# Two MLP down projections by a seven-product scheme, in two passes of two token tiles

## The diff under test

The four quarters of a step are: two halves of the hidden features, two halves of the output columns. Two token tiles, two feature chunks of each half and two column halves make a 2 by 2 product of blocks, which is now done by seven products of sums of blocks (a11, a12, s4, s2, s1, s3, a22) where eight were done. A slot holds 4 chunks by all 1024 columns, so that a pass over the weights has eight steps; there is a pass for tiles 0 and 1 and a pass for tiles 2 and 3, each with seven PSUM banks, and the weights are loaded in both. The sums of activations are made by VectorE in a small buffer, two steps deep; the sums of weights are made in place in the slot, after the products that read the plain quarters. A bank is added to x at the end of a pass, into one to four blocks of x. The host stores w_down so that a slot is contiguous for each partition. The order of transposes, moves, norms and of the projection after the second MLP is adapted.

```diff
@@ -142,9 +142,9 @@
         blocks(t["w_up"][l])
-        for c in range(0, D, BANK):
-            for k in range(0, FF // P, KD):
-                add(t["w_down"][l], c, c + BANK, k, k + KD)
+        for _ in range(2):
+            for j in range(FF // P // 4):
+                out.append((t["w_down"][l, j].rearrange("p (k n) -> p k n", k=4), 4, D))
...
+class Folded:
+    BANK_OF = {"a11": 0, "a12": 1, "s4": 2, "s2": 3, "s1": 4, "s3": 5, "a22": 6}
+    ADDS = {"a11": ((0, 0), (0, 1), (1, 0), (1, 1)), "a12": ((0, 0),), "s4": ((0, 1),), "s2": ((0, 1), (1, 1), (1, 0)),
+            "s1": ((0, 1), (1, 1)), "s3": ((1, 1), (1, 0)), "a22": ((1, 0),)}
+    EARLY, LATE, LAST = ("a11", "a12", "s4"), ("s1", "s3", "s2", "a22"), ("s2", "s1", "s3", "a22")
+
+    def __init__(self, g, act, per, sums):
+        self.g, self.act, self.per, self.sums = g, act, per, sums
+        self.first, self.n, self.base = g.taken, 2 * per, g.tiles
+        for _ in range(self.n):
+            g.tiles += 1
+            g.done_at.append(g.tiles)
+        g.taken += self.n
+        self.summed, self.mixed, self.early_done, self.late_done, self.added = (g.counter("fold_" + n) for n in (
+            "summed", "mixed", "early", "late", "added"))
+        self.freed, n = {}, 0
+        for name in self.EARLY + self.LAST:
+            n += len(self.ADDS[name])
+            self.freed[name] = n
+        self.all = n
+
+    def quarter(self, j, h, b):
+        return self.g.slot(self.first + j, 4, D)[:, 2 * h:2 * h + 2, b * BANK:b * BANK + BANK]
+
+    def rows(self, j, h, r):
+        k = 2 * (h * self.per + j % self.per)
+        m = 2 * (j // self.per) + r
+        return self.act[:, k:k + 2, m * P:m * P + P]
+
+    def product(self, j, name, a, b):
+        bank = self.g.psum[:, self.BANK_OF[name], :]
+        for k in range(2):
+            mm = self.g.nc.tensor.matmul(bank, a[:, k, :], b[:, k, :], start=(j % self.per == 0 and k == 0),
+                                         stop=(j % self.per == self.per - 1 and k == 1))
+        return mm
+
+    def early(self, pe, j):
+        g = self.g
+        gi = self.first + j
+        pe.wait_ge(g.landed[gi % RING], 16 * (gi // RING + 1))
+        if j == self.per:
+            pe.wait_ge(*self.added.at(self.freed["a11"]))
+        self.product(j, "a11", self.rows(j, 0, 0), self.quarter(j, 0, 0)).then_inc(self.early_done.up(), 1)
+        if j == self.per:
+            pe.wait_ge(*self.added.at(self.freed["a12"]))
+        self.product(j, "a12", self.rows(j, 1, 0), self.quarter(j, 1, 0)).then_inc(self.early_done.up(), 1)
+        pe.wait_ge(*self.summed.at(4 * j + 4))
+        if j == self.per:
+            pe.wait_ge(*self.added.at(self.freed["s4"]))
+        self.product(j, "s4", self.sums[:, j % 2, 3], self.quarter(j, 1, 1)).then_inc(self.early_done.up(), 1)
+
+    def late(self, pe, j, names):
+        s = self.sums[:, j % 2]
+        for name in names:
+            if j == self.per:
+                pe.wait_ge(*self.added.at(self.freed[name]))
+            if name == "s1":
+                pe.wait_ge(*self.mixed.at(4 * j + 1))
+                self.product(j, name, s[:, 0], self.quarter(j, 0, 0)).then_inc(self.late_done.up(), 1)
+            elif name == "s3":
+                pe.wait_ge(*self.mixed.at(4 * j + 2))
+                self.product(j, name, s[:, 2], self.quarter(j, 0, 1)).then_inc(self.late_done.up(), 1)
+            elif name == "s2":
+                pe.wait_ge(*self.mixed.at(4 * j + 3))
+                self.product(j, name, s[:, 1], self.quarter(j, 1, 1)).then_inc(self.late_done.up(), 1)
+            else:
+                pe.wait_ge(*self.mixed.at(4 * j + 4))
+                self.product(j, name, self.rows(j, 1, 1), self.quarter(j, 1, 0)).then_inc(self.g.tiles_done, 1)
+
+    def sum_rows(self, dve, j):
+        v, s = self.g.nc.vector, self.sums[:, j % 2]
+        if j >= 2:
+            dve.wait_ge(self.g.tiles_done, self.base + j - 1)
+        v.tensor_tensor(s[:, 0], self.rows(j, 0, 1), self.rows(j, 1, 1), ALU.add).then_inc(self.summed.up(), 1)
+        v.tensor_tensor(s[:, 2], self.rows(j, 0, 0), self.rows(j, 0, 1), ALU.subtract).then_inc(self.summed.up(), 1)
+        dve.wait_ge(*self.summed.at(4 * j + 1))
+        v.tensor_tensor(s[:, 1], s[:, 0], self.rows(j, 0, 0), ALU.subtract).then_inc(self.summed.up(), 1)
+        dve.wait_ge(*self.summed.at(4 * j + 3))
+        v.tensor_tensor(s[:, 3], self.rows(j, 1, 0), s[:, 1], ALU.subtract).then_inc(self.summed.up(), 1)
+
+    def mix_weights(self, dve, j):
+        v = self.g.nc.vector
+        b11, b12, b21, b22 = (self.quarter(j, h, b) for h in range(2) for b in range(2))
+        dve.wait_ge(*self.early_done.at(3 * j + 1))
+        v.tensor_tensor(b11, b12, b11, ALU.subtract).then_inc(self.mixed.up(), 1)
+        dve.wait_ge(*self.early_done.at(3 * j + 3))
+        dve.wait_ge(*self.mixed.at(4 * j + 1))
+        v.tensor_tensor(b12, b22, b12, ALU.subtract).then_inc(self.mixed.up(), 1)
+        dve.wait_ge(*self.mixed.at(4 * j + 2))
+        v.tensor_tensor(b22, b22, b11, ALU.subtract).then_inc(self.mixed.up(), 1)
+        dve.wait_ge(*self.mixed.at(4 * j + 3))
+        v.tensor_tensor(b21, b21, b22, ALU.subtract).then_inc(self.mixed.up(), 1)
+
+    def add(self, dve, p, names, scale=None):
+        g, last = self.g, self.per * (p + 1) - 1
+        for name in names:
+            if name in self.EARLY:
+                dve.wait_ge(*self.early_done.at(3 * last + self.EARLY.index(name) + 1))
+            elif name == "a22":
+                dve.wait_ge(g.tiles_done, self.base + last + 1)
+            else:
+                dve.wait_ge(*self.late_done.at(3 * last + self.LAST.index(name) + 1))
+            n = p * self.all + self.freed[name] - len(self.ADDS[name])
+            if n:
+                dve.wait_ge(*self.added.at(n))
+            for r, b in self.ADDS[name]:
+                m = 2 * p + r
+                xs, ps = g.x[:, m, b * BANK:b * BANK + BANK], g.psum[:, self.BANK_OF[name], :]
+                if scale is None:
+                    ins = g.nc.vector.tensor_tensor(xs, ps, xs, ALU.add)
+                else:
+                    ins = g.nc.vector.scalar_tensor_tensor(xs, ps, scale[:, m:m + 1], xs, ALU.mult, ALU.add)
+                ins.then_inc(self.added.up(), 1)
+
+    def ready(self, t):
+        return self.added.at(t // 2 * self.all + (self.freed["s1"] - 1 if t % 2 == 0 else self.all))
+
+def fold_and_turn(g, act, gain, per):
...
+            @block.tensor
...
+                for j in range(fold.n):
+                    fold.early(pe, j)
+                    if j:
+                        fold.late(pe, j - 1, fold.LAST if j == per else fold.LATE)
+                    if per + 2 <= j < per + 6:
+                        u = j - per - 2
+                        if u:
+                            pe.wait_ge(*moved_a.at(u))
+                        turn(u // 2, u % 2, 7)
+                fold.late(pe, fold.n - 1, fold.LAST[:3])
+                pe.wait_ge(*moved_a.at(4))
+                turn(2, 0, 7)
+                turn(2, 1, 0)
+                fold.late(pe, fold.n - 1, fold.LAST[3:])
+                turn(3, 0, 1)
+                turn(3, 1, 2)
+
+            @block.vector
...
+                fold.sum_rows(dve, 0)
+                fold.sum_rows(dve, 1)
+                row_scales(g)
+                for j in range(fold.n):
+                    if j == per:
+                        fold.add(dve, 0, fold.LAST[:3], g.rstd2)
+                        fold.sum_rows(dve, j + 1)
+                        fold.add(dve, 0, fold.LAST[3:], g.rstd2)
+                    if j == per - 1:
+                        fold.add(dve, 0, fold.EARLY, g.rstd2)
+                    fold.mix_weights(dve, j)
+                    if j not in (0, per, fold.n - 1):
+                        fold.sum_rows(dve, j + 1)
+                fold.add(dve, 1, fold.EARLY, g.rstd2)
+                fold.add(dve, 1, fold.LAST[:3], g.rstd2)
+                move(2, 7)
+                fold.add(dve, 1, fold.LAST[3:], g.rstd2)
+                move(3, 1)
+
...
     with ExitStack() as ctx:
         u = g.sb("m_u0", [P, FF // P, SEQ], ctx=ctx)
         project(g, "m_up0", FF // BANK, g.hT, squared_relu(g, u), cols=True, engines="va")
-        add_and_turn(g, u, col(g, "g_mix", 1), kgroups=4, scaled=True)
+        fold_and_turn(g, u, col(g, "g_mix", 1), FF // P // 4)
...
-def second_inputs(g, u, mod, aq, head_sums, square, diag, st):
+def second_inputs(g, u, mod, aq, head_sums, square, diag, st, sums):
...
+            def queries(m):
+                w = g.slot(aq_group, KD, BANK)
+                if m == 0:
+                    pe.wait_ge(g.landed[aq_group % RING], 16 * (aq_group // RING + 1))
+                pe.wait_ge(*fold.added.at(fold.all + fold.freed[fold.LAST[m]]))
+                if m >= 2:
+                    pe.wait_ge(*moved_v.at(m - 1))
+                    pe.wait_ge(*moved_a.at(m + 3))
                 for k in range(KD):
```

(218 more changed lines are left out.)

## The computation

```python
def mlp(h, w_up, w_down):
    return jnp.square(jax.nn.relu(h @ w_up)) @ w_down
...
        x = x + mlp(rmsnorm(x, g_mlp[i]), w_up[i], w_down[i])
```

## Where the time went without the edit

| | before |
|---|---|
| median of 3 runs | 3019.49 us (3012.93 to 3019.72) |
| profiled execution, its own time | 3019.15 us |
| its span in the profile | 3017.4 us |
| TensorE matmul busy | 2816.8 us (93%) |
| VectorE busy | 762.7 us (25%) |
| ScalarE busy | 437.7 us (15%) |
| bytes moved | 570.70 MB, mean 189 GB/s |
| first down projection's matmuls run | 725.6 to 946.8 us |
| second down projection's matmuls run | 1461.9 to 1695.3 us |

### Its profile

One profiled execution on the slowest core, in us unless ns is written; L12 is line 12 of the kernel. 1 busy time (PEld: TensorE's weight loads), 2 busy tenths in 40 slices (PEclk: granted clock), 3 DMA queues, 4 the chain that ended last, 5 costly groups with the idle time before them and its releaser, 6 DMA issues. The chain is left out here.

```text
span 3017.4 us, 24596 instructions
## 1 busy us (share of the span) xinstructions
PE 2816.8 (93%) x9741; PEld 1274.1 (42%) x9741; DVE 762.7 (25%) x1934; ACT 437.7 (15%) x966; POOL 56.5 (2%) x149
## 2 busy tenths in 40 slices
PE   8999998999999999999999899797999888889898
PEld 4546554444444444444544444454333323323232
DVE  2398532010001313340000244644111111111111
ACT  2124422000001012211000122341000000000000
POOL 0000000000000000110000010000000000000000
PEclk9999999999999999999999999898999999999999
DMA  7130021221221211672122111223999999999998
GB/s 282 70 109 18 1 69 57 84 84 56 84 84 60 84 48 47 223 269 84 56 84 74 43 52 56 77 85 152 429 428 428 428 429 428 428 428 429 429 428 366
DMA packets 107471, 570.70 MB, mean 189 GB/s; under 512 B 11578, under 2 KB 12364, under 8 KB 82940
## 3 DMA queue, kind: packets, MB, share of 16 engines
q1 hardware_dynamic: 99248, 538.64, 44.3%
q0 software_dynamic: 6768, 29.43, 2.8%
q10 hardware_dynamic: 1372, 1.51, 0.2%
HBM read 567.43 MB, written 6.32 MB: 190 GB/s over the span
## 5 line engine op out<-in xcount | busy, mean ns | idle before, releaser
L205 PE MATMUL banks<-hT,ring 128*128 128x512 f32 x1024 | 441.3, 594 | 5.1 <-PEq L298 5.1
L205 PEld LDWEIGHTS banks<-hT,ring 128*128 128x128 f32 x1024 | 195.0, 191 | 250.3 <-issue 250.3
L2897 PE MATMUL banks<-ring,second_arena 128*64 128x512 f32 x1024 | 232.0, 597 | 29.7 <-DMA ring<-in_w_up 16.0
L1979 PE MATMUL banks<-ring,second_arena 128*128 128x512 f32 x512 | 222.5, 597 | 0.0
L324 PE MATMUL banks<-ring,m_u 128*128 128x512 f32 x512 | 220.3, 592 | 1.6 <-PEq L178 1.6
L2897 PE MATMUL banks<-second_arena 128*64 128x512 f32 x768 | 174.5, 598 | 17.4 <-DMA second_arena<-in_w_gate 15.1
L1979 PEld LDWEIGHTS banks<-ring,second_arena 128*128 128x128 f32 x512 | 98.2, 192 | 122.9 <-issue 122.9
L324 PEld LDWEIGHTS banks<-ring,m_u 128*128 128x128 f32 x512 | 97.0, 190 | 123.4 <-issue 123.4
L2897 PEld LDWEIGHTS banks<-ring,second_arena 128*64 128x64 f32 x1024 | 70.0, 136 | 184.1 <-issue 133.6
L2897 PE MATMUL banks<-ring,mod 128*64 128x512 f32 x512 | 114.7, 597 | 13.5 <-DMA ring<-in_w_down 13.5
L3017 DVE TENSOR_TENSOR x_rows<-banks,x_rows 128x512 f32<-128x512 f32 x64 | 44.3, 692 | 282.5 <-PE banks L2933 282.5
(11 more groups left out here) (560 smaller groups left out, 2875.3 us busy)
## 6 DMA issues: line engine op xcount, KB each, us to landing
ring<-in_w_up SPq DMA_DIRECT2D x48, 2048.0 KB, 30.4
ring<-in_w_down SPq DMA_DIRECT2D x48, 2048.0 KB, 33.5
ring<-in_w_gate SPq DMA_DIRECT2D x32, 2048.0 KB, 34.0
second_arena<-in_w_gate SPq DMA_DIRECT2D x32, 2048.0 KB, 30.7
second_arena<-in_w_down SPq DMA_DIRECT2D x24, 2048.0 KB, 35.4
second_arena<-in_w_up SPq DMA_DIRECT2D x16, 2048.0 KB, 32.4
hT<-in_w_up SPq DMA_DIRECT2D x16, 2048.0 KB, 33.8
second_arena<-in_w_ada POOLq DMA_DIRECT2D x32, 768.0 KB, 4.7
```

Of the source, the lines that this page charges most:

```text
L205: mm = nc.tensor.matmul(o, w[:, k, a:z], src[:, ka, 0:ntok], start=(ka == 0), stop=(ka == kc * kgroups - 1))
L1979: mm = nc.tensor.matmul(g.psum[:, b * NT + m, :], u[:, ka, m * P:m * P + P], w[:, k, :], start=(ka == 0), stop=(ka == KD * kgroups - 1))
L2897: mm = nc.tensor.matmul(g.psum[64 * e:64 * e + 64, bank, :], lhs(q * half + k)[:, 64 * e:64 * e + 64], w[:, e, k, :], start=first, stop=last)
```

## Measured

New time over old: 0.9753, so faster.

The changed kernel takes 2943.32 us (median of 4 runs, 2942.59 to 2943.85) against 3019.38 us for the kernel before on the same chip: a ratio of 0.9753, with a 95% interval of 0.9736 to 0.9770. The forecast was 2964 us, at best 2955 us. The direction and the main term were right; 21 us more came back than was forecast.

The account below looks back on a forecast made before the run. Where the change acts, TensorE alone was taken to bound the kernel. The terms summed as 3019.5 - 55 - 2 + 2 = about 2964 us, with a range of 2955 to 2982 us.

Parts of the forecast that it names:

- TensorE bounds both projections: Both down projections: TensorE alone sets the time, so 64 records fewer save 27.5 us in each, 55 us in all.
- VectorE makes the sums: Down projection steps: sums take 6.7 of 12 us; at the turn of the passes, 23.9 of 24.1 us, wait 0 to 2.
- The second reading of the weights: Weight loads: a slot every 12 us against 7.8 us to land, three slots ahead, so no wait.
- The first projection pays 1 us at its end: First MLP's end: about 1 us lost, as the last bank addition stands between last product and last transposes.
- The second projection gains about 3 us at its end: Second MLP's end: TensorE's 3.35 us wait for a norm is covered by the next projection's first tile.
- The strongest way to the other side: Down projections: one call in two slows to 0.56 us a record, 58 us return, about 3023 us; chance of slower 0.04.

## Afterwards

### Why the forecast had the direction right and the size wrong

The kernel is faster mainly because TensorE does an eighth less work in two stages that it alone bounds: with an eighth product put back into every step, and all else of the change left, the time rose by 57.6 us, from 2943.3 to 3000.9 us. Of the rest, 18.5 us, most is the order of the work at the end of the second projection: the kernel before with only the turns there moved one tile later, and all eight products, took 3000.6 us and not 3019.4, and 15.8 of these 18.8 us were gained in that stage. The other 3 us are not located and lie within the scatter of the runs.

- *TensorE bounds both projections, and 128 records of 0.43 us, 55 us, go straight off the path.* Right. The eighth product added 54.9 us of busy time to the two projections, 0.43 us a record.
- *VectorE makes the sums in 6.7 us of a step of 12, with at most 2 us of wait at the turn of the passes.* Right: 4 x 1.225 + 4 x 0.42 = 6.6 us, 20 us of work without a break at the turn, and no wait of TensorE. The Trainium skill, VectorE: DVE Perf Modes, section on the TRN2 errata, gives (N + 151)/0.96 ns for a float32 add of two tensors; by that an estimate for 1024 and 256 columns is 1224 and 424 ns. The trace agrees, with means of 1222 to 1225 and 417 to 425 ns.
- *The second reading of the weights costs nothing.* Right: a slot landed in 8.0 us, and one is needed every 12 us; no wait for a load stands in either stage.
- *The first projection pays 1 us at its end.* The wait is there (0.8 us), but the stage still shrank by 27.6 us: the next stage began 3.5 us after the last product (920.8 to 924.3 us) and not 4.5 us (947.4 to 951.8).
- *The second projection gains about 3 us at its end, by the one wait of 3.35 us for a norm.* This is the step that failed: the wait and its cure were right, but the term was priced from one wait, and the clock behind it was put at nothing. The turn of a tile stood right behind the next tile's products. VectorE's program had the norm behind the addition of that next tile's bank, so that the addition and the norm's chain of thirteen short instructions began only when those products were done, and TensorE waited 3.35 us for them. That happened for three tiles, not one: 10.0 us. And TensorE came out of each wait at a lower granted clock (0.64 to 0.70 in the next 3.6 to 4.7 us), which cost the products, the turns and the query projection another 5.4 us. With only the turns moved, this stage took 256.2 us and not 272.0: 15.8 us where 3 were forecast. The sum with that term right is 2964 - 12.8 = 2951 us, under the range that was given (2955 to 2982 us). A norm that VectorE does before the addition, as soon as its input is ready, is another way to take these waits away; it was not tried.
- *The strongest way to the other side: products of two calls lose their pace and bring back 58 us.* It did not come about: such records ran at 0.43 us. Why the lone products of the experts, from which it was read, are slower (0.56 us a record) was not tried.
- Of the 7.9 us between 2951 and 2943.3 us, 5.5 us lie in stages that the change does not touch, which is luck as far as the forecast goes; the other 2.4 us fit, to the rounding, two small costs that were forecast and did not come (2 us at the turn of the passes, 1 us at the first end).

On the clock, the Trainium skill, TensorE: Matmul & The Clock Gate, section Terms, prices throttled time at about that time multiplied by one minus the ratio granted. By it, with each stretch at its mean granted clock, the three stretches behind the waits cost 3.6 x 0.30 + 3.7 x 0.34 + 4.7 x 0.36 = 4.0 us, an estimate; the rows show 5.4 us, so the order of size agrees, and the measurement decides; it takes in records outside the three stretches (the two stretches of 10.3 us between them were granted 0.94 and 0.96).

### What to carry to other kernels

Where one engine runs at its pace from end to end of a stage, as here, work taken off it can come back one for one, as long as the helper's work fits within a step and is begun a step early; price that fit at the tightest place, here the turn of the passes. Count a wait by the view that sums it over the stage, not by the row where it was first seen, and price the slower clock of the records that follow it as well. And look for the wait that a rewrite removes by the way: two changed places in the program of the old kernel gave 18.8 us by themselves, where the whole change gave 76.1.

### What the runs showed of the hardware that was not expected

A wait of the same length need not be followed by the same clock. After the first projection TensorE stands idle for 2.55 us both before the change and with seven products in the second MLP alone; the next 16 records took 8.80 us before, at a granted clock of 0.81, and 7.10 us in the other run, at 1.00. In the attention stage of the last block, which the change does not touch, the same waits are followed by work at two paces. TensorE's timeline there before the change:

```profile
1918.77 4.03 PE L2202 MATMUL banks<-second_arena 128*128 128x129 f32 x20 [2.64 <-DVE second_arena L2357]
1929.74 8.31 PE L2503 MATMUL banks<-ident,second_arena 128*128 128x128 f32 x48 [6.95 <-PEq L2130]
```

and after it:

```profile
1845.04 2.47 PE L2428 MATMUL banks<-second_arena 128*128 128x129 f32 x20 [2.64 <-DVE second_arena L2583]
1854.46 6.84 PE L2729 MATMUL banks<-ident,second_arena 128*128 128x128 f32 x48 [6.95 <-PEq L2356]
```

The same 68 records behind the same two waits take 12.34 us in one and 9.31 us in the other. The granted clock over the 20 records was 0.60 before and 1.00 after, over the 48 records 0.64 and 0.78. The lower clock did not stay away after the change: the 12 records behind the next wait were granted 0.66 before and 0.53 after, and took 4.61 and 5.37 us. The stage is 85.8 us long before (1913.9 to 1999.7) and 82.8 us after (1840.2 to 1923.0). With the order of the turns alone it took 86.4 us and with the eighth product 86.3 us, with seven products in the second MLP alone 83.6 us. Its instructions are the same in all five kernels; the time at which it begins is not. So some 3 us of this kernel's total come or go without any change to the stage, and they should not be put down to the edit itself. Each kernel has one trace, so it is not shown whether they go with the kernel or differ from run to run; why the lower clock fell on other records is open as well.
